# Differential layer: scores with queries on the partitions, the two maps subtracted before one product with the values

## The diff under test

In the differential heads a score tile has 128 queries on the partitions and up to 512 keys in the columns: for each block of queries, both maps' near keys (two blocks, with bias and mask), then the far keys in chunks of 512. There are 96 such chunks for each head, so 96 steps. ScalarE's exponential and VectorE's product with the bias also sum each row (`accum_out`), in place of the column of ones. When a block of queries is complete, VectorE forms the weight from the sums, and combines the two maps, 512 columns (a part) at a step; TensorE transposes a part one step later (up to four 128 x 128 blocks), VectorE or ScalarE (in turns) copies it out of PSUM, and TensorE multiplies it with the values. There are 40 parts for each head. Transposes and products stand after the score and ahead of the projection piece of their step. Normalisation and gate go by blocks of 128 queries rather than 256.

Also changed: the start loads and projects queries and keys of two chunks of x ahead of the values (`first_chunks`), and the row arithmetic of the output stage goes in quarters of a row of 512 columns rather than halves; unit 15 ends with 16 empty steps rather than 12.

```diff
+CHUNKS = []
+for i in range(16):
+    near = max(i - 1, 0) * 128
+    for lo, hi in [(near, (i + 1) * 128)] + [(k, min(k + 512, near)) for k in range(0, near, 512)]:
+        CHUNKS += [(i, m, lo, hi - lo) for m in range(2)]
+FIRST_CHUNK = [min(t for t in range(NC) if CHUNKS[t][0] == i) for i in range(16)]
+LAST_CHUNK = [max(t for t in range(NC) if CHUNKS[t][0] == i) for i in range(16)]
+PARTS = [math.ceil((i + 1) / 4) for i in range(16)]
+
...
+WEIGH_STEP, GATE_STEP = [], []
+for n in range(128):
+    end = n // 16 * NC + LAST_CHUNK[n % 16] + 1
+    WEIGH_STEP.append(max(end, WEIGH_STEP[-1] + PARTS[(n - 1) % 16]) if n else end)
+    GATE_STEP.append(WEIGH_STEP[n] + PARTS[n % 16] + 7)
...
+parts = 0
+for n in range(128):
+    t = WEIGH_STEP[n]
+    place(WEIGH, 8, t, n)
+    for c in range(PARTS[n % 16]):
+        what = (n, c, parts)
+        place(COMBINE, 8, t + c, what)
+        place(TURN_A, 8, t + 1 + c, what)
+        place(OUT_A, 8, t + 2 + c, what)
+        place(PRODUCT, 8, t + 3 + c, what)
+        parts += 1
+    PART_END[n] = parts
+    place(OUT_O, 8, t + 3 + PARTS[n % 16], n)
+    place(SQUARE_HEAD, 8, t + 4 + PARTS[n % 16], n)
+    place(GATE, 8, GATE_STEP[n], n)
...
+        for q, after in enumerate((5, 6, 9, 10)):
+            place(AFFINE, U, t + after, (b, q))
         for h in range(2):
-            place(AFFINE, U, t + 4 + 2 * h, (b, h))
-            place(STORE, U, t + 5 + 2 * h, (b, h))
...
+            def score_chunk(U, t):
+                i, m, lo, w = CHUNKS[t]
+                G = EXPS[U] + t
+                if t == 0:
+                    e.wait_ge(s_out[Q], 8 * (U + 1))
+                    e.wait_ge(s_out[K], 16 * U + 8 if U > 8 else 16 * U + 16)
+                e.wait_ge(s_exp, G - 1)
+                e.matmul(pb[t % 2][:, 0:w], lhsT=q_of(U)[:, m, i * 128:(i + 1) * 128], rhs=k_of(U)[:, m, lo:lo + w],
+                         start=True, stop=True).then_inc(s_score, 1)
+
+            def turn_difference(n, c, a):
+                e.wait_ge(s_comb, a + 1)
+                if a < 2:
+                    e.wait_ge(s_free, 128)
+                else:
+                    e.wait_ge(s_oa[a % 2], a // 2)
+                for k in range(min(4, n % 16 + 1 - 4 * c)):
+                    ins = e.transpose(turn_a[4 + a % 2][:, k * 128:(k + 1) * 128], p_of(n, 0)[:, (4 * c + k) * 128:(4 * c + k + 1) * 128],
+                                      ident[:])
+                ins.then_inc(s_ta, 1)
+
+            def product(n, c, a):
+                U, i = 8 + n // 16, n % 16
+                e.wait_ge(s_oa[a % 2], a // 2 + 1)
+                if c == 0:
+                    if i == 0:
+                        e.wait_ge(s_out[K], 16 * (U + 1))
+                    if n < 2:
+                        e.wait_ge(s_free, 128)
+                    else:
+                        e.wait_ge(s_ov, n - 1)
+                for k in range(min(4, i + 1 - 4 * c)):
+                    ins = e.matmul(pb[6 + n % 2][:, 0:256], lhsT=AT[:, a % NAT, k * 128:(k + 1) * 128], rhs=v_diff(U)[:, 4 * c + k, :],
+                                   start=(c == 0 and k == 0), stop=(4 * c + k == i))
+                ins.then_inc(s_prod, 1)
+
...
+            def first_chunks():
                 for s in range(SLICES):
-                    e.wait_ge(s_x0[s], 16)
-                    e.wait_ge(s_w0[s], 3 * 16)
-                    k0, k1 = s * KC // SLICES, (s + 1) * KC // SLICES
-                    X = x_chunk(0, 0)
-                    for kind in (Q, K):
-                        for m in range(2):
-                            for kc in range(k0, k1):
-                                ins = e.matmul(pb[2 + 2 * kind + m], lhsT=W[:, kind, kc, m * 128:(m + 1) * 128], rhs=X[:, kc, :],
-                                               start=(kc == 0), stop=(kc == KC - 1))
-                            if s == SLICES - 1:
-                                ins.then_inc(s_proj, 1)
-                    for b in range(4):
...
-                    if t < NT:
+                    if U < 8 and t < NT:
                         scores(U, t)
+                    elif U >= 8 and t < NC:
+                        score_chunk(U, t)
+                    for what in at_step(TURN_A, U, t):
+                        turn_difference(*what)
+                    for what in at_step(PRODUCT, U, t):
+                        product(*what)
                     for g, quarter in pieces:
                         piece(g, quarter)
-                    if LAG <= t < NT + LAG:
+                    if U < 8 and LAG <= t < NT + LAG:
                         values(U, t - LAG)
 
...
+            def exponential_chunk(U, t):
+                i, m, lo, w = CHUNKS[t]
+                n = (U - 8) * 16 + i
+                e.wait_ge(s_score, EXPS[U] + t + 1)
+                if (U, t) in NEAR:
+                    k = NEAR[U, t]
+                    if k >= FIRST_NEAR + 2:
+                        e.wait_ge(s_near, k - 1)
+                    e.activation(out=Pf[k % 2][:, 0:w], in_=pb[t % 2][:, 0:w], func=AF.Exp, scale=SCALE).then_inc(s_exp, 1)
                 else:
+                    if p_last(n) >= 0:
+                        e.wait_ge(s_ta, PART_END[p_last(n)])
+                    if n == LATE:
+                        e.wait_ge(s_proj, PROJECTED[GROUP[Z, 15, 7]])
+                    e.activation(out=p_of(n, m)[:, lo:lo + w], in_=pb[t % 2][:, 0:w], func=AF.Exp, scale=SCALE,
+                                 accum_out=lsum[:, n % 2, m, 1 + lo // 512:2 + lo // 512]).then_inc(s_exp, 1)
+
+            def difference_out(n, c, a):
+                w = min(512, 128 * (n % 16 + 1) - 512 * c)
+                e.wait_ge(s_ta, a + 1)
+                if a >= NAT:
+                    e.wait_ge(s_prod, a - NAT + 1)
+                e.activation(out=AT[:, a % NAT, 0:w], in_=turn_a[4 + a % 2][:, 0:w], func=AF.Copy).then_inc(s_oa[a % 2], 1)
+
+            def square_head(n):
+                e.wait_ge(s_ov, n + 1)
+                if n >= 2:
+                    e.wait_ge(s_ssq, n - 1)
+                e.activation(out=junk_head[:, n % 2, :], in_=ov[n % 4], func=AF.Square,
+                             accum_out=hst[:, n % 4, 5:6]).then_inc(s_ssq, 1)
 
...
+            def multiply_chunk(U, t):
+                i, m, lo, w = CHUNKS[t]
+                n, k = (U - 8) * 16 + i, NEAR[U, t]
+                e.wait_ge(s_exp, EXPS[U] + t + 1)
+                if p_last(n) >= 0:
+                    e.wait_ge(s_ta, PART_END[p_last(n)])
+                if n == LATE:
+                    e.wait_ge(s_proj, PROJECTED[GROUP[Z, 15, 7]])
+                e.scalar_tensor_tensor(out=p_of(n, m)[:, lo:lo + w], in0=Pf[k % 2][:, 0:w], scalar=TOP, in1=EB[:, U % 2, 256 - w:256],
+                                       op0=ALU.min, op1=ALU.mult, accum_out=lsum[:, n % 2, m, 0:1]).then_inc(s_near, 1)
+
+            def weigh_maps(n):
+                U, i = 8 + n // 16, n % 16
+                h = lambda k, l: hst[:, n % 4, k:l]
+                e.wait_ge(s_exp, EXPS[U] + LAST_CHUNK[i] + 1)
+                e.wait_ge(s_near, NEAR[U, FIRST_CHUNK[i] + 1] + 1)
+                e.reduce_sum(out=h(0, 2), in_=lsum[:, n % 2, :, 0:1 + math.ceil(max(i - 1, 0) / 4)], axis=AX.X).then_inc(s_weigh, 1)
+                e.wait_ge(s_weigh, 3 * n + 1)
+                e.reciprocal(out=h(2, 4), in_=h(0, 2)).then_inc(s_weigh, 1)
+                e.wait_ge(s_weigh, 3 * n + 2)
+                e.scalar_tensor_tensor(out=h(4, 5), in0=h(0, 1), scalar=neglam, in1=h(3, 4), op0=ALU.mult, op1=ALU.mult).then_inc(s_weigh, 1)
+                e.wait_ge(s_weigh, 3 * n + 3)
+
+            def combine(n, c, a):
+                P = [p_of(n, m)[:, 512 * c:min(512 * (c + 1), 128 * (n % 16 + 1))] for m in range(2)]
+                e.scalar_tensor_tensor(out=P[0], in0=P[1], scalar=hst[:, n % 4, 4:5], in1=P[0], op0=ALU.mult, op1=ALU.add).then_inc(s_comb, 1)
+
+            def difference_out(n, c, a):
+                w = min(512, 128 * (n % 16 + 1) - 512 * c)
+                e.wait_ge(s_ta, a + 1)
+                if a >= NAT:
+                    e.wait_ge(s_prod, a - NAT + 1)
+                e.tensor_copy(out=AT[:, a % NAT, 0:w], in_=turn_a[4 + a % 2][:, 0:w]).then_inc(s_oa[a % 2], 1)
...
-            def diff_first_map(R):
-                c = R % 2 * 8
-                e.wait_ge(s_acc, 2 * R + 1)
-                e.reciprocal(out=rin[:, c:c + 2], in_=ps[:, 4:6, 256]).then_inc(s_rcp, 1)
-                e.wait_ge(s_rcp, 2 * R + 1)
-                e.tensor_scalar_mul(out=o0n[:, 0, :], in0=pb[4][:, 0:256], scalar1=rin[:, c:c + 1])
-                e.tensor_scalar_mul(out=o0n[:, 1, :], in0=pb[5][:, 0:256], scalar1=rin[:, c + 1:c + 2]).then_inc(s_free, 1)
-
-            def diff_second_map(R):
-                c = R % 2 * 8
-                e.wait_ge(s_acc, 2 * R + 2)
-                e.reciprocal(out=rin[:, c + 2:c + 4], in_=ps[:, 6:8, 256]).then_inc(s_rcp, 1)
-                e.wait_ge(s_rcp, 2 * R + 2)
```

(154 more changed lines are left out.)

193 lines of the change are left out of this document (87 added, 106 removed).

## What the kernel has to compute

```python
def diff_mixer(h, w_in, lam_q, lam_k, subln_g, w_out, rel_bias, layer_idx):
    q, k, v, z = split(h @ w_in)
    ...
    for i in range(S // Q_BLOCK):                 # 16 blocks of 128 queries
        ...
        s = einsum('bqhmd,bkhmd->bhmqk', q[:, q0:kl], k[:, :kl]) * scale
        s = where(mask, s + bias[None, :, None], -inf)
        p = softmax(s)                            # (B, H, 2, Q, kl)
        a = p[:, :, 0] - lam * p[:, :, 1]
        outs.append(einsum('bhqk,bkhe->bqhe', a, v[:, :kl]))
    o = concatenate(outs, axis=1)
    o = o * rsqrt(mean(o * o, axis=-1) + RMS_EPS) * subln_g
    o = (o * (1.0 - lambda_init))
    return (o * silu(z)) @ w_out
# each layer: x <- layer_norm(ALPHA * x + mixer(x))
```

## Baseline

| | us |
|---|---|
| time, median of 3 runs | 2979.85 |
| profiled execution, its own time | 2979.8 |
| its span, slowest core | 2978.0 |
| TensorE busy | 2898.4 (97%) |
| VectorE busy | 1124.3 (38%) |
| ScalarE busy | 1259.0 (42%) |
| chain that ended last | PE 90%, DVE 3%, issue 3%, DMA 2%, ACT 1% |

### Its profile

How to read it: one execution, slowest core, us unless ns; L and a number is a source line. 1 busy time by engine, 2 the same in 40 slices (tenths; PEclk the granted TensorE clock), 3 DMA queues, 4 the chain that set the end, 5 groups by cost and what they waited for, 6 DMA issues and landing times.

```text
span 2978.0 us, 64545 instructions; the slowest of 8 cores (2968.6 to 2978.0 us)
## 1 busy us (share of the span) xinstructions
PE 2898.4 (97%) x22022; PEld 2003.6 (67%) x22022; DVE 1124.3 (38%) x2833; ACT 1259.0 (42%) x3142; POOL 157.4 (5%) x319
## 2 busy tenths in 40 slices
PE   5999999999999999999999999999999999999998
PEld 2768685858686867544476867777776868586543
DVE  0232323232222223445424343434344443446555
ACT  0144555455554554654404343434343443444421
POOL 1000000000000000000000000000000000000000
PEclk8999999999999999999999999999999999999999
DMA  9422223233313114344421222222222131114454
GB/s 139 84 47 49 52 49 54 48 61 52 57 35 95 37 38 151 118 139 163 129 43 35 49 53 38 44 51 51 51 51 46 35 94 24 40 63 140 136 179 156
DMA packets 80043, 221.41 MB, mean 74 GB/s; under 512 B 7376, under 2 KB 43000, under 8 KB 69624
## 3 DMA queue, kind: packets, MB, share of 16 engines
q0 software_dynamic: 16992, 92.41, 18.5%
q1 hardware_dynamic: 62744, 124.87, 13.0%
HBM read 259.31 MB, written 68.69 MB: 110 GB/s over the span
## 4 chain that ended last, share of the span: by engine, by line
PE 90%; DVE 3%; issue 3%; DMA 2%; ACT 1%; POOL 0%; DVEq 0%; another core or an unknown queue 0%; POOLq 0%; ACTq 0%; SPq 0%
PE ps L414 29%; PE ps L409 28%; PE ps L428 12%; PE ps L531 12%; PE ps L505 8%; DMA W<-w_in 1%; PE ps L440 1%; DVE E L836 1%; PE ps L448 0%; DMA gd<-GF 0%; DVE T L676 0%; DVE E L840 0%; ACT T L572 0%; DVE E L687 0%; PE ps L474 0%
## 5 line engine op out<-in xcount | busy, mean ns | idle before, releaser
L409 PE MATMUL ps<-H,W 128*128 128x512 bf16 x4032 | 1015.0, 379 | 2.6 <-DMA H<-x_t 2.6
L414 PE MATMUL ps<-W,H 128*128 128x256 bf16 x7872 | 1005.1, 273 | 0.0
L414 PEld LDWEIGHTS ps<-W,H 128*128 128x128 bf16 x7872 | 767.0, 98 | 84.6
L531 PE MATMUL ps<-H,PT 128*128 128x129 bf16 (+1 forms) x4352 | 718.9, 247 | 3.6 <-DVE PT L750 3.3
L582 ACT ACTIVATE PT<-ps,FD 128x256 bf16<-128x256 f32 (+1 forms) x1152 | 512.3, 461 | 470.9 <-PE ps L505 467.4
L505 PE MATMUL ps<-H 128*128 128x256 bf16 (+1 forms) x2304 | 604.9, 267 | 11.3 <-ACT PT L582 10.3
L531 PEld LDWEIGHTS ps<-H,PT 128*128 128x128 bf16 x4352 | 418.1, 98 | 245.1 <-issue 8.9
L409 PEld LDWEIGHTS ps<-H,W 128*128 128x128 bf16 x4032 | 387.8, 98 | 285.7 <-issue 5.7
L428 PE MATMUL ps<-H,W 128*128 128x512 bf16 x2048 | 487.1, 380 | 15.0 <-DVE E L687 8.9
L590 ACT ACTIVATE PT<-ps 128x256 bf16<-128x256 f32 x784 | 292.8, 383 | 428.5 <-PE ps L505 427.5
L428 PEld LDWEIGHTS ps<-H,W 128*128 128x128 bf16 x2048 | 196.3, 98 | 208.3 <-issue 26.0
(11 more groups left out here) (90 smaller groups left out, 1425.1 us busy)
## 6 DMA issues: line engine op xcount, KB each, us to landing
W<-w_in POOLq DMA_DIRECT2D x60, 1024.0 KB, 10.2
gd<-GF SPq DMA_DIRECT2D x128, 128.0 KB, 1.9
wo_bf<-w_out POOLq DMA_DIRECT2D x32, 512.0 KB, 12.7
E<-x SPq DMA_DIRECT2D x32, 512.0 KB, 5.1
H<-wo_bf SPq DMA_DIRECT2D x8, 2048.0 KB, 10.3
W<-gd SPq DMA_DIRECT2D x32, 512.0 KB, 4.4
x1d<-E SPq DMA_DIRECT2D x32, 512.0 KB, 2.9
E<-x1d SPq DMA_DIRECT2D x32, 512.0 KB, 4.9
```

The costliest lines, as they stand in the source:

```text
L409: ins = e.matmul(out, lhsT=w_tile(n)[:, kc, m * 128:(m + 1) * 128], rhs=x_chunk(li, tc)[:, kc, :], start=(kc == 0), stop=(kc == KC - 1))
L414: ins = e.matmul(out[:, bb * 256:(bb + 1) * 256], lhsT=x_block(li, 2 * idx + bb)[:, kc, :], rhs=w_tile(n)[:, kc, :], start=(kc == 0), stop ...
L531: ins = e.matmul(out, lhsT=PT[:, G % NPT, at * 128:(at + 1) * 128], rhs=rhs, start=first, stop=last or (I == 0 and k == 0))
```

## On the chip

The edit cost 4.7% of the run time.

| | before | after |
|---|---|---|
| time, us | 2979.9 | 3118.5 |
| ratio, 95% interval | | 1.047 (1.044 to 1.050) |
| span of the profiled core, us | 2978.0 | 3117.1 |
| first score of the differential heads, us | 1577.7 | 1551.7 |

The change made the kernel 139 us slower. (The times are of undisturbed runs; in others one die ran at a lower clock, with both kernels.) The differential stage begins 26 us earlier and ends 139 us later, so it takes 165 us more.

What follows compares the result with a forecast made beforehand. TensorE was taken to set the time: 2980 less 59 of columns, plus 36 of stalls and 8 in the last head, less 6 in the output stage, gives 2959; 2954 us predicted as queues may hide stalls, range 2918 to 2998.

Steps and rivals of the forecast that it cites:

- about 98 us of VectorE in 148 for each head: Differential heads: VectorE estimated at 98 us per head, against 148 us of TensorE work in 96 steps of 1.5 us.
- the strongest way to the other side: VectorE's and ScalarE's in-order queues lock at every row: 15 us or more per head, about 3045 us; over 2% slower 0.09.

## Looking back

### Why the prediction was wrong

The main cause: in TensorE's program the transposes and products of the subtracted maps stand ahead of the projection piece of their step, one step behind the work that feeds them, and that work takes longer than the step. TensorE lost 228 us, nearly all of it in this way and 219 of it right ahead of transposes and products, against 60 us that the columns saved. (The loss is the distance from each of TensorE's starts to the next, less the columns of what had started, beyond what the kernel before shows by the same reckoning.) With the transposes and products moved behind the piece, and nothing else changed, the kernel took 2954 us in place of 3118.5, and the loss fell to 62 us. With that and one step more of distance it took 2930 us, 1.7% less than the kernel before.

Point by point:

- The prediction said that the score columns stay, that the products halve and that 136 transposes for each head come in, net 59 us less. That was right: at 0.424 ns a column, 2176 products of 257 columns before come to 237 us, and 1088 products of 256 and 1088 transposes of 128 after to 118 and 59, 60 us less. Once most of the waits were taken away, the saving showed in the time.
- It said that waits would take back 36 us in the heads and 8 more in the last. This is the step that failed: 228 us were lost, about 24 in each of the first seven heads and 55 in the last. It saw that the combine must land within one step ahead of the transposes, but charged a stall only where the eviction of a gate group stands in the way, 4 to 5 us for each head. What it charged came true: 17 of the waits for a combine, 36 us, have a gate group's eviction ahead of the weights on VectorE. What it left out was the rest. It did not add up the chain of a row's end. From a row's last score to its first transposes the trace has 3.1 us with VectorE free: exponential, read of its sum, three weight operations, combine. TensorE had 2.1 us of work to put there, so a row's end costs as a rule: 98 visible waits for a combine, 125 us, 94 of them at the first part of one of the 128 rows. In 43 of these waits, 37 us, VectorE was idle just before the weights; in 34 more, besides the 17, the weights stood behind other evictions, gates, copies or output rows. Moving the evictions of projections back in VectorE's order, nothing else, took about half of them out of the way and brought 3075 us, a gain of only 43.
- It counted the copies of the transposes as VectorE's load, not as something to wait for. They stand in the in-order programs of ScalarE and VectorE behind evictions that wait for pieces TensorE does in that very step. With the distance to the combine made one step longer the kernel still lost 118 us, and of the 94 us of it that are visible waits ahead of transposes and products 58 were for copies.
- It gave about 98 us of VectorE in 148 for each head as a reason for stalls. Load was not the cause in the first seven heads: VectorE was busy 506 of 1000 us in the slow kernel, and in the kernel that took 2930 us the same operations kept it busy 469 of 800 us, with TensorE at 789.
- It named as the strongest way to the other side that the in-order queues lock to each other at every row, 15 us or more for each head, about 3045 us. In kind that was what happened, with TensorE's program standing for both of them, at nearly twice the size (28 us a head in the mean). The outcome it leads to, over 2% slower, had been given a chance of 0.09.
- A gain that it did not foresee hid part of the miss. It counted 6 us from the finer row arithmetic and nothing from the reordered start; the first layer gained 26. The first attention score came at 151.4 us in place of 161.6. The output projection of the first layer took 275.6 us from its first matmul to its last in place of 286.6. The rest, about 5 us, lies between them and just after. No run undid these parts one at a time, so which edit gave what stays open.

The Trainium skill, "Perfetto Trace Analysis", section "Optimization Strategy", advises to find the gaps on the busiest engine, see which semaphore ends them, and make that dependency start sooner or end faster. The trace agrees on the finding: the gaps and their releasers name the combine and the copies. What paid here was a third way, to give the waiting engine independent work first.

Part of the 228 us is a lower clock. In nine stretches, 38 us in all, TensorE's granted clock stood at 0.5 (1.2 GHz) in the changed kernel's differential stage; before the change there was none there. From 2601.7 to 2608.5 us, for one, it fell while TensorE stood 3.15 us for a combine, and four projection matmuls of 512 columns then took 1.91 us in place of 1.03. About 17 us of the loss, some of it waits, fall into these stretches.

What also stays open is the last 37 us that the kernel with both shifts still loses in the differential stage, 30 of them at the transposes, most for combine and copies; no run took these away. Some 27 of the 37 lie in the last head, where rows of the output stage come on top and VectorE is busy 116 of 167 us. There load may be part of the cause; no run separates it from order.

### What to carry to other kernels

When a new stage is fed by other engines and put into an in-order program, add up the whole serial chain from its last input to its use, small operations and evictions that stand ahead of them included, and compare it with the work that stands between in the consumer's program; the engines' loads did not show it here. If a step has both dependent and independent work, put the independent piece first: here that swap alone was worth 165 us of 3118.5. A saving in columns is real only as far as the waits it brings are hidden.

### What the runs showed of the hardware

A sum taken along with an operation is a second instruction: ScalarE's read of the sum took 0.19 us after each exponential and VectorE's 0.08 us after each bias product, and ScalarE's is part of the serial chain above. The Trainium skill, "VectorE: DVE Perf Modes", section "Two Vector instructions with no wait between them", says that a VectorE operation which writes out its accumulator is two instructions, and the trace agrees. A chain of tiny operations is not tiny either: from the start of the reduction over 8 columns to the start of the combine, three operations on a few columns took 0.85 us at a row's end, where VectorE had nothing else to do. And a copy of 512 columns of bf16 out of PSUM took 0.59 us on ScalarE and 0.42 us on VectorE.
